# Gated delta rule as T(V − K S), with the 128-wide products spread over the slots of the level chain

## The edit

The update is computed as u = T(V − K S): the product K S is formed from the keys as they stand, VectorE scales its rows and subtracts it from the turned values, and one product with T follows. The product T K, its negated copy and GpSimd's scaled keys for it go. The block behind the last level goes as well: the products of the step before (u, outputs, growth), those of this step, and the first ones of the next step (decay, keys by keys, keys by queries) stand between x and the turn of levels 1 to 6, in two pairs of banks, with one semaphore count for each direction in place of one for both. The turned blocks move to banks 2 and 3. In the first step, where S is zero, the products with S are left out, and in the last step the turned keys. VectorE, ScalarE and GpSimd follow the new order; the table of semaphore counts is rebuilt for it (not shown).

```diff
+        KS = KE_W
+        PAIR_A, PAIR_B = 4, 6
+        CONTENT = dict(u=PAIR_A, o=PAIR_B, ds=PAIR_A, dec=PAIR_B, vt=PAIR_A, kt=PAIR_B, row=PAIR_A, ks=PAIR_B, kk=PAIR_A, kq=PAIR_B)
...
-            def weights(st):
-                after(pe, "dve", st, "x6b")
-                after(pe, "pool", st, "ke")
-                after(pe, "act", st, "row")
-                for d, e in EIGHT:
-                    mm = pe.matmul(bank(6, d, e), sq(KE_W, d, e), sq(XT[st % 2], d, e), start=True, stop=True)
-                inc(mm)
-
...
             def updates(st):
-                after(pe, "dve", st, "w")
-                after(pe, "act", st, "vt")
-                for d, e in EIGHT:
-                    pe.matmul(bank(6, d, e), sq(XT[st % 2], d, e), sq(VT_U, d, e), start=True, stop=False)
-                    mm = pe.matmul(bank(6, d, e), sq(KE_W, d, e), sq(ST, d, e), start=False, stop=True)
-                inc(mm)
+                for d, name in WAYS:
+                    after(pe, "dve", st, "x6" + name)
+                    if st:
+                        after(pe, "dve", st, "r" + name)
+                        after(pe, "act", st, "row" + name)
+                    else:
+                        after(pe, "act", st, "vt" + name)
+                    for e in range(4):
+                        mm = pe.matmul(bank(bank_of("u", st), d, e), sq(XT[st % 2], d, e), sq(VT_U, d, e), start=True, stop=True)
+                    inc(mm)
 
...
+            def state_products(st):
+                for d, name in WAYS:
+                    after(pe, "dve", st - 1, "s" + name)
+                    after(pe, "act", st, ("vt" if st == NCH - 1 else "kt") + name)
+                    for e in range(4):
+                        mm = pe.matmul(bank(bank_of("ks", st), d, e), chunk(4 + e, st, d), sq(ST, d, e), start=True, stop=True)
                     inc(mm)
...
-                if l == 2:
-                    turn_keys(st)
-                elif l == 3:
-                    turn_values(st)
-                elif l == 4:
-                    rows(st)
-                turn_level(st, l)
+                fill(st, l)
...
+                fill(st, l)
...
-            for m in range(NCH + 1):
-                if m < NCH:
-                    decay(m)
-                if m:
-                    weights(m - 1)
-                if m < NCH:
-                    raw_products(m)
-                if m:
+            def fill(m, l):
+                tail, more = m > 0, m + 1 < NCH
+                if l == 1 and tail:
                     updates(m - 1)
+                if l == 2 and tail:
                     outputs(m - 1)
-                    if m < NCH:
+                if l == 3:
+                    if tail:
                         growth(m - 1)
-                if m < NCH:
-                    turn_first(m)
-                    for l in range(1, LEVELS - 1):
-                        level(m, l)
-                    last_level(m)
+                    if more:
+                        decay(m + 1)
+                if l == 4:
+                    turn_values(m)
+                    if more:
+                        turn_keys(m)
+                    if tail:
+                        rows(m)
+                if l == 5:
+                    if tail:
+                        state_products(m)
+                    if more:
+                        key_products(m + 1)
+                if l == 6 and more:
+                    query_products(m + 1)
+
+            decay(0)
+            key_products(0)
+            query_products(0)
+            for m in range(NCH):
+                turn_first(m)
+                for l in range(1, LEVELS - 1):
+                    level(m, l)
+                last_level(m)
+            updates(NCH - 1)
+            outputs(NCH - 1)
...
+            def rest(st):
+                for d, name in WAYS:
+                    after(dve, "dve", st, "ks" + name)
+                    after(dve, "act", st, "vt" + name)
+                    inc(dve.tensor_tensor(way_of(VT_U, d), way_of(VT_U, d), way_of(KS, d), ALU.subtract))
...
+            def state_rows(st):
+                for d, name in WAYS:
+                    after(dve, "pe", st, "ks" + name)
+                    inc(dve.tensor_tensor(by_heads(way_of(KS, d)), by_heads(filled("ks", st, d)), way_bc(gates[:, 2], st, d), ALU.mult))
...
-            for m in range(NCH + 1):
-                st = m - 1
-                if m:
-                    after(dve, "pe", st, "wt")
-                    inc(dve.tensor_scalar(KE_W, pair(6), -1.0, None, ALU.mult))
...
+            masked_decay(0)
+            off_diagonal(0)
+            first_inverse(0)
+            for m in range(NCH):
+                tail, more = m > 0, m + 1 < NCH
                 inv = XT[m % 2]
...
+                if m > 1:
+                    rest(m - 1)
...
+                    if l == 1:
+                        weighted_queries(m)
+                        if m > 1:
+                            scaled_queries(m - 1)
+                    if l == 2 and tail:
+                        add_outputs(m - 1)
+                        if m > 1:
+                            faded_state(m - 1)
+                    if l == 3 and tail:
+                        grown_state(m - 1)
+                    if l == 4 and more:
+                        masked_decay(m + 1)
+                    if l == 5:
+                        if tail:
+                            state_rows(m)
+                        if more:
+                            off_diagonal(m + 1)
+                    if l == 6 and more:
+                        first_inverse(m + 1)
+            rest(NCH - 1)
+            scaled_queries(NCH - 1)
+            dve_attention_parts(dve, n)
+            add_outputs(NCH - 1)
...
-                    inc(pool.tensor_tensor(quad((DEC_B if l % 2 else LAB_B)[:, 0:HW]), quad(NH), level_masks(l), ALU.mult))
-                    if l == 4:
-                        after(pool, "act", st, "kt")
-                        if st:
-                            after(pool, "pe", st - 1, "u")
-                        inc(pool.tensor_tensor(eight(KE_W), eight(KT), step_bc(gates[:, 2], st), ALU.mult))
-                        after(pool, "pool", st, "ke")
-                        inc(pool.tensor_tensor(eight(KT), eight(KT), step_bc(kscale, st), ALU.mult))
```

More of the change, by code:

```diff
@@ new lines, in ways, with pe_fills @@
+            def ways(who, st, *names):
+                for name in names:
+                    mark(who, st, name + "f", name + "b")
+            def pe_fills(m, l):
+                head, tail, more = m < NCH, m > 0, m + 1 < NCH
+                if l == 1 and tail:
+                    ways("pe", m - 1, "u")
+                if l == 2 and tail:
+                    ways("pe", m - 1, "o")
+                if l == 3:
+                    if tail:
+                        ways("pe", m - 1, "ds")
+                    if more:
+                        ways("pe", m + 1, "dec")
+                if l == 4:
+                    ways("pe", m, "vt")
+                    if more:
+                        ways("pe", m, "kt")
+                    if tail:
+                        ways("pe", m, "row")
+                if l == 5:
+                    if tail:
+                        ways("pe", m, "ks")
+                    if more:
+                        ways("pe", m + 1, "kk")
+                if l == 6 and more:
+                    ways("pe", m + 1, "kq")
@@ new lines, in delta_marks @@
+            ways("pe", 0, "dec", "kk", "kq")
+            ways("act", 0, "dec")
+            mark("dve", 0, "lab", "xt0")
+            mark("pool", 0, "lam")
+            mark("pool", 1, "lam")
+            for m in range(NCH):
+                tail, more = m > 0, m + 1 < NCH
+                mark("pe", m, "y0")
+                for l in range(1, LEVELS):
+                    ways("pe", m, f"y{l}")
+                    if l < LEVELS - 1:
+                        ways("pe", m, f"x{l}")
+                    pe_fills(m, l)
+                    ways("pe", m, f"t{l}" if l < LEVELS - 1 else f"x{l}")
+                    ways("act", m, f"y{l}")
+                    if l == 1 and tail:
+                        ways("act", m - 1, "u")
+                    if l == 3 and more:
+                        ways("act", m + 1, "dec")
+                    if l == 4:
+                        ways("act", m, "vt")
+                        if more:
+                            ways("act", m, "kt")
+                        if tail:
+                            ways("act", m, "row")
+                    if l < LEVELS - 1:
+                        ways("act", m, f"t{l}")
+                    if l < LEVELS - 1:
+                        mark("pool", m, f"b{l}")
+                if m + 2 < NCH:
+                    mark("pool", m + 2, "lam")
+                if more:
+                    mark("pool", m, "kg")
+                mark("dve", m, "x0")
+                if m > 1:
+                    ways("dve", m - 1, "r")
```

(264 more changed lines are left out.)

198 lines of the change are left out of this document (50 added, 148 removed).

## What the kernel has to compute

```python
def gated_delta_chunked(q, k, v, log_a, beta, s0):
    ...
    lmat = jnp.where(strict, beta[..., :, None] * decay * kk, 0.0)
    rhs = jnp.concatenate([beta[..., None] * v, (beta * jnp.exp(g))[..., None] * k], axis=-1)
    sol = lax.linalg.triangular_solve(jnp.eye(GDN_CHUNK, dtype=f32) + lmat, rhs,
                                      left_side=True, lower=True, unit_diagonal=True)
    u0, w = sol[..., :dv], sol[..., dv:]
    ...
    def step(s, inp):
        u0_c, w_c, aqk_c, qg_c, kg_c, gl_c = inp
        u = u0_c - w_c @ s
        o = qg_c @ s + aqk_c @ u
        s = gl_c[..., None, None] * s + jnp.swapaxes(kg_c, -1, -2) @ u
        return s, o
```

## Baseline

| what | value |
| --- | --- |
| time, median of 3 runs | 3593.35 us (3589.75 to 3594.62) |
| the profiled execution, its time and span | 3589.66 us, span 3587.6 us |
| TensorE matmul, busy | 3456.5 us, 96% of the span |
| VectorE, ScalarE, GpSimd, busy | 1619.0, 1190.0, 1174.4 us |
| 400 to 600 us: TensorE, VectorE, ScalarE, GpSimd busy | 178.07, 93.00, 68.19, 42.95 us of 200 |
| 1000 to 1200 us: TensorE busy | 198.25 us of 200 |

### Profiler output for the unedited kernel

The page is one execution under the profiler, slowest core; times in us unless marked ns, Lnnn a source line. Parts: engine busy times, 40 slices in busy tenths (PEclk is TensorE's granted clock), DMA queues, the critical chain, the costliest instruction groups (busy, mean ns, idle before and its releaser), DMA issues.

```text
span 3587.6 us, 60934 instructions
## 1 busy us (share of the span) xinstructions
PE 3456.5 (96%) x24522; PEld 3010.5 (84%) x24522; DVE 1619.0 (45%) x2764; ACT 1190.0 (33%) x1834; POOL 1174.4 (33%) x812
## 2 busy tenths in 40 slices
PE   8999988889999999999999999999999999999998
PEld 6777878878788788788888889978999998778887
DVE  6966644436221222677651235555412455564121
ACT  4544432233111112345432233255212332542122
POOL 1221112212322233222255454223444532235453
PEclk9999999999999999999999999999999999999999
DMA  5310000002432422111223232112222221123232
GB/s 230 112 65 30 32 2 2 2 13 65 154 130 79 154 93 70 53 48 44 64 90 104 88 105 71 54 48 67 93 94 85 96 71 54 42 78 98 94 95 92
DMA packets 65450, 274.71 MB, mean 77 GB/s; under 512 B 9841, under 2 KB 10993, under 8 KB 62065
## 3 DMA queue, kind: packets, MB, share of 16 engines
q1 hardware_dynamic: 61280, 268.53, 22.2%
q10 hardware_dynamic: 3984, 3.53, 0.3%
HBM read 269.93 MB, written 2.10 MB: 76 GB/s over the span
## 4 chain that ended last, share of the span: by engine, by line
issue 51%; PE 22%; POOL 19%; DVE 6%; ACT 1%; POOLq 0%; PEld 0%; PEldq 0%; DVEq 0%; ACTq 0%
POOL w_lo L386 18%; PE ps L403 10%; PE ps L1484 3%; DVE arena L1772 1%; DVE arena L1758 1%; PE ps L502 1%; PE ps L1994 1%; PE ps L1567 1%; PE ps L2000 0%; DVE arena L1828 0%; PE ps L1545 0%; POOLq L381 0%; POOL delta_bufs L2291 0%; DVE arena L1777 0%; PE ps L1555 0%
## 5 line engine op out<-in xcount | busy, mean ns | idle before, releaser
L386 POOL TENSOR_TENSOR w_lo<-raw,w_hi 128x512 fp32r<-128x512 f32 (+1 forms) x760 | 1101.9, 1471 | 2144.1 <-ACT w_hi L326 2144.1
L326 ACT CAST w_hi<-raw 128x1024 fp32r<-128x1024 f32 (+1 forms) x380 | 419.8, 1105 | 1585.4 <-PE ps L403 1263.4
L403 PE MATMUL ps<-act_hi,w_hi 128*128 128x512 f32 (+2 forms) x2048 | 579.3, 338 | 9.3 <-POOL w_lo L386 3.7
L403 PE MATMUL ps<-act_lo,w_hi 128*128 128x512 f32 (+2 forms) x2048 | 576.8, 336 | 0.0
L403 PE MATMUL ps<-act_hi,w_lo 128*128 128x512 f32 (+2 forms) x2048 | 576.8, 336 | 0.0
L403 PEld LDWEIGHTS ps<-act_hi,w_hi 128*128 128x128 f32 x2048 | 359.9, 188 | 63.8 <-issue 23.5
L403 PEld LDWEIGHTS ps<-act_hi,w_lo 128*128 128x128 f32 x2048 | 362.1, 188 | 41.9
L403 PEld LDWEIGHTS ps<-act_lo,w_hi 128*128 128x128 f32 x2048 | 362.1, 188 | 41.0
L403 PE MATMUL ps<-ff_hi,w_hi 128*128 128x512 f32 (+2 forms) x1056 | 297.1, 336 | 0.0
L403 PE MATMUL ps<-ff_lo,w_hi 128*128 128x512 f32 (+2 forms) x1056 | 297.0, 336 | 0.0
L403 PE MATMUL ps<-ff_hi,w_lo 128*128 128x512 f32 (+2 forms) x1056 | 297.0, 336 | 0.0
(11 more groups left out here) (494 smaller groups left out, 6149.0 us busy)
## 6 DMA issues: line engine op xcount, KB each, us to landing
raw<-in_gu SPq DMA_DIRECT2D x176, 512.0 KB, 3.4
arena<-in_ada SPq DMA_DIRECT2D x24, 2048.0 KB, 8.1
raw<-in_dn SPq DMA_DIRECT2D x64, 704.0 KB, 4.1
raw<-in_in SPq DMA_DIRECT2D x56, 512.0 KB, 3.5
raw<-in_even_in SPq DMA_DIRECT2D x28, 512.0 KB, 3.4
raw<-in_odd_in SPq DMA_DIRECT2D x24, 512.0 KB, 3.4
raw<-in_out SPq DMA_DIRECT2D x16, 512.0 KB, 3.5
raw<-in_even_out SPq DMA_DIRECT2D x8, 512.0 KB, 3.5
```

Source lines behind the costliest of these rows:

```text
L326: act.copy(w_hi[:, j, 0:cols], raw[:, j, 0:cols]).then_inc(s["hi_ready"], 1)
L386: ins = pool.tensor_tensor(w_lo[:, j, c], raw[:, j, c], w_hi[:, j, c].bitcast(F32), ALU.subtract)
L403: mm = pe.matmul(ps[:, 2 * j + b, 0:cn], wt[:, j, w], acts[:, k, c0:c0 + cn], start=(k == 0 and wt is w_hi and acts is hi), stop=(k == kt ...
```

## Expected

TensorE's own queue was taken to set the delta stage's time; 16 us of products plus 17 us of waits minus 5 us added gave 28 us saved, so 3565 us, range 3557 to 3575.

## On the chip

Change in run time: -1.4%.

The kernel takes 3542.27 us (median of 4 runs, 3535.95 to 3550.59) against 3593.98 us before; the ratio is 0.986 with a 95% interval of 0.9838 to 0.9882.

The account below looks back on a forecast made before the run.

Parts of the forecast that it names:

- The products: TensorE in the delta stage: T K in every step and first-step products with a zero state go, about 16 us saved.
- The waits that were counted: TensorE's waits for growth, outputs and VectorE's turn at levels 1, 5 and 6: 17 of 22.4 us counted as gone.
- the step that failed: Allowance of 5 us lost: junction wait may grow, and ScalarE has up to six evictions in level 4 before its copy.
- The junction: Between two steps: TensorE's 4.7 us wait for VectorE's first inverse stays and may grow, within the 5 us added.
- The mechanism: Delta stage: in the new order another product stands in the place of each counted wait, 17 us gone.
- The rival: VectorE and ScalarE, working in order, delay each of 36 levels by 1.1 us: 40 us lost, 3600 us; slower 0.03.

## Review

### Why the prediction was wrong

**The main cause.** The prediction had the direction right and the size wrong: 28 us forecast, 51.7 us measured. About 17 us of the gain is work that TensorE no longer does, and about 28 us is waits of TensorE for the engines that empty its PSUM banks or prepare its operands. The waits went chiefly because of how results are handed over: in two halves, one for each direction, and through two pairs of PSUM banks. With ScalarE's evictions taken whole again, and nothing else changed, the stage took 9.4 us more (238.8 against 229.4 us). In a kernel whose u (a step's update), outputs and growth of the state stand back to back in one block, whole evictions cost 13.6 us of the time (3554.2 against 3540.6 us), and making growth wait for the outputs of both directions, as one pair of banks with one count had it, cost 5.3 us of the stage. Together that is about 19 of the 28 us; the two were put back one at a time.

**The products: right, a little short.** The prediction counted 16 us: the product T K (triangular inverse by keys) in all six steps, and the products with a zero state. With the new algebra alone, in the old order, a step went from 47.9 to 46.1 us, the price of eight products, and the kernel from 3590.0 to 3580.3 us. The change drops two more groups that were not counted, the first step's decay rows and the last step's turned keys. That makes 72 products at 0.223 us (1.79 us for eight) and eight transposes at 0.118 us (0.94 us for eight): 17.0 us, of which the 48 products T K were tested by themselves.

**The waits that were counted: too cautious.** The prediction took 17 us of the 22.4 us listed for growth, for the outputs and for the turn (the transposition at the end of a level), since the last step has no next step to fill its slots. All 22.4 us went. The listed rows held less for the last step than that: growth's wait and the turn's at level 1 came five times, not six, so only one wait of the outputs (1.1 us) and two of the turn (0.7 us) were its own. In the last step of the new kernel the outputs follow u directly, with no product between them, and do not wait: the first direction of u is copied while TensorE forms the second. The 4.1 us that the prediction gave to the turn at levels 5 and 6 are level 5 alone, once for each direction in six steps; the last level has no turn.

**The waits that were left out: the step that failed.** Four more rows of the kernel before were not in the sum at all: the waits of y (a level's first product) for the copies of the turned block and for GpSimd's masked blocks, the last level's wait for those copies, and one wait of T K for T.

```profile
PE ps L1994 <- ACT mix_flat L2181: 4.8, 12, 0.4
...
PE ps L1994 <- POOL delta_bufs L2286: 2.8, 7, 0.4
...
PE ps L2015 <- ACT mix_flat L2181: 1.2, 6, 0.2
...
PE ps L1928 <- DVE arena L2259: 0.5, 1, 0.5
```

Instead 5 us were added, partly because ScalarE has six evictions in level 4 before it copies the turned block. It was the other way round: all 9.3 us listed here are gone, 8.9 us of them inside the stage (0.4 us lay ahead of the first y), and 0.5 us of that went with T K itself. In the kernel before, ScalarE's whole evictions stood ahead of the copies, as here at level 4; y of the next level began at 601.49 us, after a wait of 0.40 us:

```profile
600.04 1.02 ACT L2177 ACTIVATE arena<-ps 128x1024 f32<-128x1024 f32 x1 [2.75 <-PE ps L1971]
600.96 0.66 ACT L2181 ACTIVATE mix_flat<-ps 128x256 f32<-128x256 f32 x2
```

Such an instruction of 1.02 us can begin only when both directions are formed. Of the six halves of 0.60 us in the new level 4, five have run by the time the last product ends (580.07 + 1.95 = 582.02 us). With whole evictions put back, 16 waits of up to 0.5 us, 7.5 us in all, stood ahead of y again. The 2.8 us listed for GpSimd belong with them: when the algebra alone took work from GpSimd, six of its seven waits turned into waits for ScalarE's copies and the sum stayed (7.2 + 0.4 us). The last level's 1.2 us did not come back with whole evictions, so what took them away is not shown.

**The junction: right in kind, smaller in size.** The wait of y for VectorE's first inverse, where one step follows another, was expected to stay and perhaps grow. It grew from 4.7 to 7.6 us, 0.9 to 1.5 us at each of five junctions.

**The mechanism: wrong in part.** The prediction said that each wait goes because another product stands in its place. With u, outputs and growth moved back to back into one slot the kernel took 3540.6 us, the same as with a slot for each. For these three, spreading is one way to cover the waits, not the one that was needed here. The other products kept their slots in every run of the changed kernel.

**The rival.** The prediction's way to 3600 us was that VectorE and ScalarE, in order, delay each level by 1.1 us. Neither was short of time (121 and 84 us busy in a stage of 229 us), and no level waits for them but the first.

**The sum by terms**: 17.0 (products) + 22.4 + 8.4 (the left-out waits of y and of the last level, inside the stage) + 0.5 (the last T K's wait for T) − 2.9 (junction) = 45.4 us of the stage's 48.0 us. Against the forecast of 28 us that is 1.0 more for the products, 5.4 for the waits that were counted, 8.9 for those left out, and 2.1 because 2.9 us were lost in place of 5. The remaining 2.6 us were not tried by themselves; a candidate is the end of the last product before each wait, which no next product overlaps. The time's 51.7 us and the stage's 48.0 us agree within the interval of the ratio (42 to 58 us).

**What stays open.** Which part of the new order took the turn's waits at level 5 (4.1 us) was not tried. In the new order two groups of products stand there, K S and the next step's keys by keys, and VectorE has done its subtraction at 586.87 us (585.14 + 1.73), before the turn begins at 589.21 us; that fits the prediction's mechanism, but no run took these products out. At level 1 the wait (also 4.1 us) stayed away even in the run with no wide product in that slot, where VectorE's work on the state no longer stands ahead of that level's subtraction; that this is the cause is inferred. One pair of banks with a count for each direction was not run, so what the second pair adds to the halves is open. The old block at the junction as a whole, with halves and two bank pairs, was not built.

With one pair of banks growth writes where the outputs still stand, so it cannot begin before VectorE has read them. The Trainium skill, in "PSUM — Partial Sum Buffer", section "PSUM bank collisions raise a hardware error", says that two engines may not touch the same bank and quadrant at once, and that semaphores should guard PSUM by bank and quadrant, not by address. What becomes of a collision no run here shows. The changed kernel keeps to this order: the halves are cut where the banks are, and ScalarE empties one bank in 0.60 us while TensorE fills its neighbour.

### What to carry to other kernels

Where TensorE waits a little at many hand-overs, look first at how coarsely a result is handed over: one count and one eviction for two banks make the consumer wait for the second bank's product and for the whole copy, and also hold up small copies that stand behind it on the same engine. With results halved by bank and dependent products in alternate banks, the waits for u, for the outputs and for the turned copies were gone even with the products back to back. In a forecast, list every wait in the stage, the 0.4 us ones too, ask of each whether the new hand-over keeps it, and count from its row how often it comes.

### What the runs showed of the hardware

An eviction of 128x1024 by ScalarE took 1.02 us and one of 128x512 took 0.60 us: 0.42 us for 512 more elements in each partition, which leaves 0.18 us for the instruction itself (an estimate from these two). The Trainium skill, in "ScalarE: Activation LUTs", section "What ACT_TABLE_LOAD costs", gives 186 ns and 0.833 ns an element for such an instruction with immediate operands. The trace agrees: 0.42 us over 512 elements is 0.82 ns each. Over the stage ScalarE was busy 83.93 us with halves and 77.27 us with whole evictions (190 and 163 instructions), so a pair of halves costs it 0.25 us more than one whole; and yet the result is ready 0.42 us sooner, since the first half has run while TensorE forms the second direction.
